# One of the four weight sums of an up unit made by an adding transfer of GpSimd's queue

## The chip, the cores and the metric

The program runs on one core of a Trainium2 chip. The core has five engines with a queue each: TensorE (PE, with its weight loads as PEld), VectorE (DVE), ScalarE (ACT), GpSimd (POOL) and SyncE (SP), which here only issues transfers. SP, ACT and GpSimd can issue transfers between the chip's memory (HBM) and the on-chip memory. The metric is the device time of one execution in microseconds (us).

## The reference, cut to what matters

The reference runs a two-layer block with attention and a mixture of experts, and then a second two-layer block. Between them they hold five plain feed-forward networks of the same shape: the dense one of the first block's first layer, and ffn1 and ffn2 in each layer of the second. All of it is float32, on 256 tokens of width 1024; the hidden width is 2816.

```
def swiglu(h, w_in, w_out):
    a, b = jnp.split(h @ w_in, 2, axis=-1)
    return (jax.nn.silu(a) * b) @ w_out

x = x + 0.5 * swiglu(rmsnorm(x, ffn1_norm), ffn1_w_in, ffn1_w_out)
...
x = x + 0.5 * swiglu(rmsnorm(x, ffn2_norm), ffn2_w_in, ffn2_w_out)
```

## The kernel before

A network is cut into units. Eleven up units (0 to 10) each multiply the tokens with 256 columns of both halves of w_in; six down loads follow. SP loads the weights of each unit, 2 MB, into one of four slots of a ring (`load`, L483): the load into a slot waits on the semaphore `unit_used`, which counts the units that TensorE has multiplied, so as unit u ends, the load of unit u+4 is issued.

Unit 0 is multiplied as it is. Units 1 to 10 use Strassen's scheme in Winograd's form: the token tiles and the weight tiles are cut in two in each direction, and seven products of half size stand in for eight. This needs sums ahead of the products. Those of the tokens are made once for a network (`sum_tokens`). Those of the weights are made for each unit by VectorE in `sum_weights`, four elementwise operations on 128 x 1024 elements:

- L1774, o[0]: second columns of the low half of the depth plus second columns of the high half
- L1776, o[2]: first minus second columns of the low half
- L1779, o[1]: o[0] minus first columns of the low half, which waits for L1774
- L1782, o[3]: first columns of the high half minus o[1], which waits for L1779

The four go into one of two buffers, `weight_sum[u % 2]`. So the sums of unit u+2 may be written only after unit u has been multiplied. TensorE's `up_unit` waits for the unit's load, for all four sums of it (`weight_sum`) and for the fold of unit u-2, and then issues its seven products, 112 matmul instructions of 128x128 in the trace (all at L647).

After a unit VectorE adds the seven products up in `fold` (L1805 to L1814, behind a copy by ScalarE at L1468), then makes the sums of the unit after next, then the gate product (L1819). That order is written out in `network_tiles`: fold(u), sum_weights(u+2), gate_unit(u). The sums of units 1 and 2 are made ahead of the loop.

GpSimd computes small square roots for the normalizations (L564, L566) and issues a few loads: the normalization rows (L591, L600), inputs of the first block (L595, L596, L603) and the second block's tables (L610). During the networks its queue stands before a root that waits for the network's result.

Of the kernel before, what the change touches and what calls it, by code (L numbers as in the profile page):

```python
# [15 lines left out]
P = 128  # L16
# [41 lines left out]
DOWN_UNITS = (FFN_STEPS + 1) // 2  # L58
FOLDS_AHEAD = 2 * 7
FFN_UNITS = FFN_STEPS + DOWN_UNITS  # L60
EXPERT_UNIT = 3 * KT * P
EXPERT_UP = 2 * KT * P
ROUND = 7
# [149 lines left out]
def build(nc, a, out):  # L213

    with ExitStack() as ctx:
# [154 lines left out]
        def attention(jobs):  # L370
# [23 lines left out]
        ffn = Signals(new, "ffn_", hidden=1, silu=2 * FFN_STEPS + 1, gated=FFN_STEPS + 1, token_sum=4, weight_sum=4 * (FFN_STEPS - 1),  # L394
                      folded=7 * (FFN_STEPS - 1), down_sum=8 * FFN_STEPS, paired=FFN_STEPS - 4, summed=7, taken=11)


# [7 lines left out]

        def up_weights(c):

            return slot(c, 2 * KT, FF_STEP).rearrange("p (m k) n -> p m k n", m=2)

        def down_weights(c0, p):  # L410

# [148 lines left out]
        def _(pool):  # L560
# [16 lines left out]
            def layernorm_root(l, n, h):  # L577
                pool.wait_ge(*f["ln_aggr"].by(l, 2 * n + h + 1))
                root(f, l, "ln_rs", 4 + 2 * n + h, rs[:, h:h + 1], mean_var[:, h:h + 1, 1], LN_EPS)

            for n, value in enumerate((-0.5, LN_EPS, RMS_EPS)):
                nc.gpsimd.memset(consts[:, 2 * HEADS * n:2 * HEADS * (n + 1)], value).then_inc(once["consts"].sem, 1)
            pool.wait_ge(*once["consts"].by(0))

            for l in range(LAYERS):
                latent_roots(l)
                if l == 0:
                    pool.wait_ge(*once["bias"].by(0))
                else:
                    pool.wait_ge(*f["x"].by(0))  # L590
                pool.dma_start(norm_rows, a["ln_mix"][l * P:(l + 1) * P, :].rearrange("p (n d) -> p n d", n=2)).then_inc(f["norm_rows"].sem, 16)  # L591
                pool.wait_ge(*f["o_sq"].by(l))
                root(f, l, "o_rs", 3, rs[:, 0:2 * HEADS], sq[:, 0:2 * HEADS], LN_EPS)
# [17 lines left out]
            for l in range(LAYERS):  # L611
                pool.wait_ge(*s["params"].by(l))
                for h in range(HALVES):
                    half_root(l, 1, h, 3 + h)
                nc.gpsimd.affine_select(out=wsT, in_=wsT, compare_op=ALU.is_ge, fill=0.0, base=0,
                                        pattern=[[0, A_GROUPS], [1, P]], channel_multiplier=-1).then_inc(s["ws"].sem, 1)
                pool.wait_ge(*s["av_sq"].by(l))
                root(s, l, "av_rs", 5, rs[:, 4:6], sq[:, 4:6], RMS_EPS)
                for n in range(2):
                    pool.wait_ge(*s["o_aggr"].by(l, 4 * n + 4))  # L620
                    root(s, l, "o_rs", 6 + n, rs[:, 8 + 4 * n:12 + 4 * n], mean_var[:, 4 + 4 * n:8 + 4 * n, 1], LN_EPS)
                for h in range(HALVES):
                    half_root(l, 2, h, 8 + h)
                for h in range(HALVES):
                    half_root(l, 3, h, 10 + h)

# [4 lines left out]
        def _(pe):  # L631
# [65 lines left out]
            def network(which, c0, turns, begin=None, finish=None):  # L697

                def whole_unit():
# [4 lines left out]
                    for h in range(1 if begin is None else HALVES):  # L704
                        tokens = slice(0, SEQ) if begin is None else slice(h * P, (h + 1) * P)
                        for i in range(2):
                            if which > DENSE and h == 0 and i == 1:
                                pe.wait_ge(*ffn["taken"].by(which - 1))
                            for m in range(2):
# [3 lines left out]
                                if begin is not None and i == m == 0:  # L713
                                    for n in range(KT):
                                        k = begin(h, n)
                                        mm = pe.matmul(o, w[:, m, k, 0:P], xT[:, k, tokens], start=n == 0, stop=n == KT - 1)  # L716
# [10 lines left out]
                def up_unit(u, q, t):  # L727

                    w, sums = up_weights(c0 + q), weight_sum[q % 2]
                    pe.wait_ge(*landed(c0 + q, t))  # L730
                    pe.wait_ge(*ffn["weight_sum"].by(which, 4 * u))
                    if q == 2:
                        pe.wait_ge(*ffn["gated"].by(which, 2))
                    pe.wait_ge(*ffn["folded"].by(which, FOLDS_AHEAD + 7 * (u - 2)))

                    def of_weights(i, kk):
                        return lambda m, k: w[:, m, kk * KT // 2 + k, i * P:(i + 1) * P]

                    def of_sums(j):
                        return lambda m, k: sums[:, j, m, k, :]  # L740
# [1000 lines left out]
        def _(dve):  # L1741
# [21 lines left out]
            def sum_weights(which, c0, turns, u, parts):  # L1763

                w, o = up_weights(c0 + u), weight_sum[u % 2]
                low, high = (slice(kk * KT // 2, (kk + 1) * KT // 2) for kk in range(2))
                first, second = slice(0, P), slice(P, 2 * P)
                before = 4 * (u - 1)
                for part in parts:
                    if part == 0:  # L1770
                        dve.wait_ge(*landed(c0 + u, turns))
                        if u > 2:
                            dve.wait_ge(unit_used, c0 + u - 1 + SLOTS * turns)
                        v.tensor_tensor(o[:, 0], w[:, :, low, second], w[:, :, high, second], ALU.add).then_inc(ffn["weight_sum"].sem, 1)  # L1774
                    elif part == 1:
                        v.tensor_tensor(o[:, 2], w[:, :, low, first], w[:, :, low, second], ALU.subtract).then_inc(ffn["weight_sum"].sem, 1)  # L1776
                    elif part == 2:
                        dve.wait_ge(*ffn["weight_sum"].by(which, before + 1))
                        v.tensor_tensor(o[:, 1], o[:, 0], w[:, :, low, first], ALU.subtract).then_inc(ffn["weight_sum"].sem, 1)  # L1779
                    else:  # L1780
                        dve.wait_ge(*ffn["weight_sum"].by(which, before + 3))
                        v.tensor_tensor(o[:, 3], w[:, :, high, first], o[:, 1], ALU.subtract).then_inc(ffn["weight_sum"].sem, 1)  # L1782

            def sum_tokens(which):

# [879 lines left out]

def network_weights(w1, w3, w2):

    ups = [np.concatenate([tiles(w1[:, i:i + FF_STEP]), tiles(w3[:, i:i + FF_STEP])], axis=1) for i in range(0, w1.shape[1], FF_STEP)]
# [99 lines left out]
```

## Time and profile before

| what | us |
|---|---|
| median of three runs (lowest, highest) | 3119.37 (3115.87, 3119.86) |
| span of the profiled execution, first to last instruction | 3114.3 |
| median less that span: what lies around it, and the spread of the runs | 5.1 |
| TensorE busy | 3077.2 (99% of the span) |
| VectorE busy | 1329.9 (43%) |
| ScalarE busy | 445.5 (14%) |
| GpSimd busy | 53.8 (2%) |

The page gives busy times, the chain of work that ended last and the costliest groups. A share of busy time is a mean over stages with different limits; where an operation of a second engine matters is read from a stage's timeline: when it ends, and when the engine that waits for it wants it. "Idle" in brackets is the engine's wait just before an instruction, with the engine whose work ended it. Times of transfers run from issue to landing.

### The profile page before, as it was taken

To read this page: it belongs to the slowest core of one execution; us is meant where nothing else is said; L and a number is where in the kernel's file an instruction comes from. 1 tells how busy PE (TensorE), PEld (TensorE's weight loads), DVE (VectorE), ACT (ScalarE), POOL (GpSimd) and SP (SyncE) were. 2 spreads that over 40 slices of the span, in tenths; PEclk is the share of its full clock that TensorE was granted. 3 is DMA by queue.
4 is the path that set the end of the run, shared out by engine and by line. 5 is a ranking of instruction groups with operands and counts; after the bars stand their busy time and mean duration, and the time that the engine had idled before them with its cause. 6 is when DMAs were issued, how large, how long until landed. Compare 5 with 4: busy or idle time off the path is not lost.

```text
span 3114.3 us, 79630 instructions
## 1 busy us (share of the span) xinstructions
PE 3077.2 (99%) x36280; PEld 2622.3 (84%) x36280; DVE 1329.9 (43%) x2672; ACT 445.5 (14%) x1080; POOL 53.8 (2%) x87
## 2 busy tenths in 40 slices
PE   9999999999999999999998999999999999999998
PEld 6686894978699999999998967898995976999894
DVE  2252566543201110111014565754665565654565
ACT  1250000042111111111111001211100001111100
POOL 0000000000000000000000000000000000000000
PEclk9999999999999999999999999999999999999999
DMA  7424443432699999999996445433544444434442
GB/s 257 151 112 162 163 162 138 186 146 102 267 413 413 426 427 427 426 426 427 427 426 264 162 156 186 154 136 136 190 162 175 163 156 176 164 136 163 157 168 88
DMA packets 63095, 714.14 MB, mean 229 GB/s; under 512 B 7568, under 2 KB 9232, under 8 KB 11888
## 3 DMA queue, kind: packets, MB, share of 16 engines
q1 hardware_dynamic: 59184, 701.52, 57.2%
q0 software_dynamic: 1152, 8.02, 0.7%
q10 hardware_dynamic: 2624, 2.65, 0.4%
q8 instruction: 102, 1.67, 0.2%
q14 instruction: 33, 0.27, 0.0%
HBM read 709.29 MB, written 1.05 MB: 228 GB/s over the span
## 4 chain that ended last, share of the span: by engine, by line
PE 96%; DVE 2%; ACT 1%; POOL 1%; issue 0%; DMA 0%; POOLq 0%; SPq 0%; DVEq 0%; ACTq 0%
PE psum L647 49%; PE psum L850 16%; PE psum L773 10%; PE psum L860 8%; PE psum L916 4%; PE psum L880 1%; PE psum L818 1%; PE psum L1289 1%; PE psum L685 1%; PE psum L681 1%; PE psum L987 1%; PE psum L825 0%; PE psum L716 0%; PE psum L1188 0%; POOL statistics L566 0%; PE psum L680 0%
## 5 line engine op out<-in xcount | busy, mean ns | idle before, releaser
L647 PE MATMUL psum<-arena,weight_ring 128*128 128x128 f32 (+1 forms) x6624 | 922.3, 299 | 0.0
L647 PEld LDWEIGHTS psum<-arena,weight_ring 128*128 128x128 f32 x6624 | 865.4, 192 | 41.2 <-issue 3.4
L850 PE MATMUL psum<-arena,weight_ring 128*64 128x80 f32 x14336 | 530.7, 233 | 4.4 <-issue 4.4
L850 PEld LDWEIGHTS psum<-arena,weight_ring 128*64 128x64 f32 x14336 | 510.5, 137 | 10.8 <-issue 10.7
L647 PE MATMUL psum<-weight_ring,arena 128*128 128x128 f32 (+4 forms) x3244 | 487.7, 308 | 0.0
L647 PEld LDWEIGHTS psum<-weight_ring,arena 128*128 128x128 f32 x3244 | 428.2, 192 | 49.4 <-issue 30.1
L1923 DVE TENSOR_TENSOR arena<-arena,psum 128x80 f32<-128x80 f32 x224 | 53.3, 238 | 692.1 <-ACT arena L1481 692.1
L860 PE MATMUL psum<-arena,weight_ring 128*64 128x80 f32 x7168 | 281.4, 233 | 0.0
L860 PEld LDWEIGHTS psum<-arena,weight_ring 128*64 128x64 f32 x7168 | 263.0, 137 | 0.0
L1481 ACT ACTIVATE arena<-psum 128x80 f32<-128x80 f32 x224 | 53.1, 237 | 644.5 <-PE psum L850 644.5
L916 PE MATMUL psum<-weight_ring,arena 128*128 128x512 f32 x320 | 138.8, 593 | 0.0
L773 PE MATMUL psum<-weight_ring,arena 128*128 128x512 f32 x270 | 135.5, 593 | 0.0
L647 PE MATMUL psum<-arena 128*128 128x128 f32 (+2 forms) x1040 | 132.1, 280 | 0.0
L1805 DVE TENSOR_TENSOR weight_ring<-weight_ring,psum 128x256 f32<-128x256 f32 x50 | 21.1, 422 | 259.6 <-ACT weight_ring L1468 259.6
L773 PE MATMUL psum<-weight_ring 128*128 128x512 f32 x260 | 125.5, 593 | 0.0
L647 PEld LDWEIGHTS psum<-arena 128*128 128x128 f32 (+1 forms) x1040 | 122.6, 185 | 1.6 <-issue 0.5
L916 PEld LDWEIGHTS psum<-weight_ring,arena 128*128 128x128 f32 x320 | 60.4, 191 | 72.2 <-issue 72.1
L773 PEld LDWEIGHTS psum<-weight_ring 128*128 128x128 f32 x260 | 49.5, 191 | 62.0 <-issue 62.0
L773 PEld LDWEIGHTS psum<-weight_ring,arena 128*128 128x128 f32 x270 | 50.7, 191 | 60.1 <-issue 60.1
L647 PE MATMUL psum<-weight_ring 128*128 128x128 f32 x800 | 97.5, 276 | 0.0
L647 PEld LDWEIGHTS psum<-weight_ring 128*128 128x128 f32 x800 | 93.4, 192 | 0.0
L773 PE MATMUL psum<-arena,weight_ring 128*128 128x512 f32 x180 | 86.2, 593 | 0.0
(301 smaller groups left out, 2428.5 us busy)
## 6 DMA issues: line engine op xcount, KB each, us to landing
weight_ring<-in_experts SPq DMA_DIRECT2D x224, 1536.0 KB, 12.8
weight_ring<-in_ffn_up SPq DMA_DIRECT2D x44, 2048.0 KB, 7.7
weight_ring<-in_second_wide SPq DMA_DIRECT2D x42, 2048.0 KB, 7.7
weight_ring<-in_first_wide SPq DMA_DIRECT2D x34, 2048.0 KB, 8.8
weight_ring<-in_ffn_down SPq DMA_DIRECT2D x20, 2048.0 KB, 7.7
weight_ring<-in_dense_up SPq DMA_DIRECT2D x11, 2048.0 KB, 8.0
weight_ring<-in_dense_down SPq DMA_DIRECT2D x5, 2048.0 KB, 7.7
weight_ring<-in_ffn_down SPq DMA_DIRECT2D x4, 1024.0 KB, 5.1
```

Of the source, the lines that this page charges most:

```text
L647: m = pe.matmul(o, lhs, rhs, start=i == 0, stop=i == len(terms) - 1)
L681: return pe.matmul(o[:, P:MAP], q[:, P:SEQ], k, start=True, stop=True)
L685: m = pe.transpose(o[:, n * P:(n + 1) * P], weights[:, n * P:(n + 1) * P], ident[:])
L773: return pe.matmul(psum[:, bank], lhs, rhs, start=p == 0, stop=p == FFN_STEPS - 1, skip_group_check=True)
L818: mm = pe.matmul(psum[g * STRIP:(g + 1) * STRIP, k // 4, k % 4 * CAP:(k % 4 + 1) * CAP], X[:, h, at:at + STRIP], slots_hot[:, h, :], start ...
L850: mm = pe.matmul(psum[g * STRIP:(g + 1) * STRIP, q % 4, m * CAP:(m + 1) * CAP], w[:, m, k, g * STRIP:(g + 1) * STRIP], chosen[:, k, :], st ...
L860: mm = pe.matmul(psum[g * STRIP:(g + 1) * STRIP, 4 + k // 4, k % 4 * CAP:(k % 4 + 1) * CAP], w[:, at:at + STRIP], hT[:, q % 4, 0:CAP], sta ...
L880: m = pe.matmul(psum[:, 2 + 2 * h + n], tokens_hot[0:CAP, h, :], expert_rows[0:CAP, n * 512:(n + 1) * 512], start=True, stop=True)
L916: m = pe.matmul(banks(jobs, name)[:, n, :], lhs[:, k, half * P:(half + 1) * P], w[:, k, :], start=k == 0, stop=k == KT - 1, skip_group_che ...
L987: m = pe.matmul(banks(J, "latent0")[:, h, :], xT[:, k, h * P:(h + 1) * P], w[:, k, :], start=k == 0, stop=k == KT - 1, skip_group_check=True)
L1481: nc.scalar.activation(sil[:, q % 2, 0:tokens], psum[:, q % 4, 0:tokens], ACT.Silu).then_inc(moe["silu"].sem, 1)
L1923: v.tensor_tensor(hT[:, q % 4, 0:tokens], sil[:, q % 2, 0:tokens], psum[:, q % 4, apart:apart + tokens], ALU.mult).then_inc(moe["gated"].s ...
```

## The change

For units 3 to 10 of each of the five networks the first sum, o[0], is no longer made by VectorE. GpSimd's queue makes it in `move_sums`: when the buffer is free, one transfer copies the second columns of the low half, 128 rows of 4 KB, from HBM into o[0]; when that has landed, a second transfer of the same size, with `accum_op` add, adds the second columns of the high half to it. VectorE's o[1] then waits for the second transfer (`moved_sum`) in place of L1774. Units 1 and 2 keep VectorE's sum (`BY_VECTOR = 2`). So that each of the four parts of a unit's weights lies in one piece of 4 KB in a row, the host arranges the weights of an up unit by quarters, and the kernel's views of a unit follow.

```
+            def move_sums(which, c0, turns, source):
+
+                for u in range(BY_VECTOR + 1, FFN_STEPS):
+                    o = weight_sum[u % 2][:, 0].rearrange("p m k n -> p (m k n)")
+                    at, rows = FF_STEP * KT // 2, source[u * P:(u + 1) * P, :]
+                    pool.wait_ge(unit_used, c0 + u - 1 + SLOTS * turns)
+                    if u > BY_VECTOR + 1:
+                        pool.wait_ge(*ffn["moved_sum"].by(which, 32 * (u - BY_VECTOR - 1)))
+                    pool.dma_start(o, rows[:, at:2 * at]).then_inc(ffn["moved_sum"].sem, 16)
+                    pool.wait_ge(*ffn["moved_sum"].by(which, 32 * (u - BY_VECTOR) - 16))
+                    pool.dma_start(o, rows[:, 3 * at:4 * at], accum_op=ALU.add).then_inc(ffn["moved_sum"].sem, 16)
...
+                if l == 0:
+                    move_sums(DENSE, DENSE_START, 0, layer_up("dense", 0))
...
+                move_sums(2 * l + 1, BLOCK2, turns, layer_up("ffn1", l))
...
+                move_sums(2 * l + 2, FFN2_START, turns, layer_up("ffn2", l))
...
-                                    mm = product([(o, w[:, m, k, i * P:(i + 1) * P], xT[:, k, tokens]) for k in range(KT)])
+                                    mm = product([(o, w[:, k // 4, i, m, k % 4, :], xT[:, k, tokens]) for k in range(KT)])
...
-                    pe.wait_ge(*ffn["weight_sum"].by(which, 4 * u))
+                    pe.wait_ge(*ffn["weight_sum"].by(which, 3 * u))
...
-                        v.tensor_tensor(o[:, 0], w[:, :, low, second], w[:, :, high, second], ALU.add).then_inc(ffn["weight_sum"].sem, 1)
+                        if by_vector:
+                            v.tensor_tensor(o[:, 0], w[:, 0, 1], w[:, 1, 1], ALU.add).then_inc(ffn["first_sum"].sem, 1)
...
-                        dve.wait_ge(*ffn["weight_sum"].by(which, before + 1))
-                        v.tensor_tensor(o[:, 1], o[:, 0], w[:, :, low, first], ALU.subtract).then_inc(ffn["weight_sum"].sem, 1)
+                        if by_vector:
+                            dve.wait_ge(*ffn["first_sum"].by(which, u))
+                        else:
+                            dve.wait_ge(*ffn["moved_sum"].by(which, 32 * (u - BY_VECTOR)))
+                        v.tensor_tensor(o[:, 1], o[:, 0], w[:, 0, 0], ALU.subtract).then_inc(ffn["weight_sum"].sem, 1)
...
+    def quarters(i):
+        return [tiles(w[q * D // 2:(q + 1) * D // 2, i + n * P:i + (n + 1) * P]) for q in range(2) for n in range(2) for w in (w1, w3)]
```

On VectorE this is the first loop step of the dense network before: the last operations of the fold of unit 1, the four sums of unit 3, the gate product and the next fold's first operation.

```order
L1812 TENSOR_TENSOR weight_ring<-weight_ring,psum 128x2x128
L1814 TENSOR_TENSOR weight_ring<-weight_ring,psum 128x2x128
L1774 TENSOR_TENSOR arena<-weight_ring 128x1024
L1776 TENSOR_TENSOR arena<-weight_ring 128x1024
L1779 TENSOR_TENSOR arena<-arena,weight_ring 128x1024
L1782 TENSOR_TENSOR arena<-weight_ring,arena 128x1024
L1819 TENSOR_TENSOR arena<-weight_ring 128x512
L1805 TENSOR_TENSOR weight_ring<-weight_ring,psum 128x256
```

The same place after the change, where the line numbers are 24 higher for the fold and the gate product; L1797, L1803 and L1806 are the three sums that stay.

```order
L1836 TENSOR_TENSOR weight_ring<-weight_ring,psum 128x2x128
L1838 TENSOR_TENSOR weight_ring<-weight_ring,psum 128x2x128
L1797 TENSOR_TENSOR arena<-weight_ring 128x1024
L1803 TENSOR_TENSOR arena<-arena,weight_ring 128x1024
L1806 TENSOR_TENSOR arena<-weight_ring,arena 128x1024
L1843 TENSOR_TENSOR arena<-weight_ring 128x512
L1829 TENSOR_TENSOR weight_ring<-weight_ring,psum 128x256
```

One operation is gone; L1803 now waits for a transfer of another queue, with the gate product and the next fold behind it.

On GpSimd's queue this stands before, around the load of the normalization rows ahead of the dense network (the roots are pairs of L564 and L566).

```order
L595 DMA arena<-in_pT 128x512
L596 DMA arena<-in_router 128x456
L564 TENSOR_TENSOR statistics<-statistics,constants 128x1
L566 TENSOR_TENSOR statistics<-statistics,constants 128x1
L564 TENSOR_TENSOR statistics<-statistics,constants 128x1
L566 TENSOR_TENSOR statistics<-statistics,constants 128x1
L600 DMA arena<-in_ln_ffn 128x2048
L564 TENSOR_TENSOR statistics<-statistics,constants 128x1
```

And after; the pair of L590 (the copy) and L592 (the adding transfer) stands eight times, once for each of units 3 to 10, before the next root.

```order
L612 DMA arena<-in_pT 128x512
L613 DMA arena<-in_router 128x456
L565 TENSOR_TENSOR statistics<-statistics,constants 128x1
L567 TENSOR_TENSOR statistics<-statistics,constants 128x1
L565 TENSOR_TENSOR statistics<-statistics,constants 128x1
L567 TENSOR_TENSOR statistics<-statistics,constants 128x1
L617 DMA arena<-in_ln_ffn 128x2048
L590 DMA arena<-in_dense_up 128x1024
L592 DMA arena<-in_dense_up 128x1024
```

Sixteen transfers of GpSimd's queue have moved in between the load of the rows and the roots that follow the network; the same is so in the four networks of the second block.

## Rows read from the trace of the kernel before

**Rows 1.** The page: busy time by engine, and the chain by engine.

```profile
PE 3077.2 (99%) x36280; PEld 2622.3 (84%) x36280; DVE 1329.9 (43%) x2672; ACT 445.5 (14%) x1080; POOL 53.8 (2%) x87
...
PE 96%; DVE 2%; ACT 1%; POOL 1%; issue 0%; DMA 0%; POOLq 0%; SPq 0%; DVEq 0%; ACTq 0%
```

**Rows 2.** Groups of VectorE: line, operation, forms, count, busy us, mean ns, idle.

```profile
L1774 DVE TENSOR_TENSOR arena<-weight_ring 128x1024 f32<-128x1024 f32 x50 | 60.9, 1218 | 1.0 <-DMA weight_ring<-in_ffn_up 1.0
```

**Rows 3.** Chain within the last network (start, us, what), and its busy times.

```profile
2914.92 75.15 PE psum L647 x673
...
2915.00:2990.00 75.00, 75.00 (x674) 75.00 (x673) 39.68 (x63) 5.40 (x11) 0.00 (x0) 1.00 0.46 169
```

**Rows 4.** Timeline of one unit of that network: start us, us, engine, line, operation.

```profile
2927.79 12.83 SPq L483 DMA_DIRECT2D weight_ring<-in_ffn_up  x2
2927.80 0.37 ACT L1468 COPY weight_ring<-psum 128x256 f32<-128x256 f32 x1 [12.12 <-PE psum L647]
2928.20 0.42 DVE L1805 TENSOR_TENSOR weight_ring<-weight_ring,psum 128x256 f32<-128x256 f32 x1 [11.73 <-ACT weight_ring L1468]
...
2930.53 1.22 DVE L1774 TENSOR_TENSOR arena<-weight_ring 128x1024 f32<-128x1024 f32 x1
...
2932.80 1.22 DVE L1779 TENSOR_TENSOR arena<-arena,weight_ring 128x1024 f32<-128x1024 f32 x1
...
2934.05 1.23 DVE L1782 TENSOR_TENSOR arena<-weight_ring,arena 128x1024 f32<-128x1024 f32 x1
2935.19 0.68 DVE L1819 TENSOR_TENSOR arena<-weight_ring 128x512 f32<-128x512 f32 x1
...
2940.30 0.37 ACT L1468 COPY weight_ring<-psum 128x256 f32<-128x256 f32 x1 [9.03 <-PE psum L647]
2940.71 0.42 DVE L1805 TENSOR_TENSOR weight_ring<-weight_ring,psum 128x256 f32<-128x256 f32 x1 [4.83 <-ACT weight_ring L1468]
```

**Rows 5.** Transfers by issuing line: queue, count, KB each, median us to landing.

```profile
weight_ring<-in_ffn_up SPq DMA_DIRECT2D x44, 2048.0 KB, 7.7
...
arena<-in_tables POOLq DMA_DIRECT2D x1, 722.0 KB, 4.8
arena<-in_pT POOLq DMA_DIRECT2D x2, 256.0 KB, 2.9
```

**Rows 6.** Timeline at 103: a load of SP and a transfer of GpSimd.

```profile
103.24 0.33 SPq L483 DMA_DIRECT2D weight_ring<-in_first_wide  x1
...
103.50 0.74 POOL L591 DMA_DIRECT2D arena<-in_ln_mix  x1 [72.95 <-DVE arena L2117]
```

**Rows 7.** Lines L591 and L483 at 103: these two transfers and their landing.

```profile
L591 POOL DMA_DIRECT2D arena<-in_ln_mix x1: 740/740/740, 103.5 to 103.5; - x1
...
DMA to landing us min/median/max: 11.0/11.0/11.0
...
L483 SPq DMA_DIRECT2D weight_ring<-in_first_wide x1: 328/328/328, 103.2 to 103.2; - x1
...
DMA to landing us min/median/max: 9.9/9.9/9.9
```

**Rows 8.** Stretch of in_pT: us, busy of each engine, clock, DMA share, GB/s.

```profile
228.00:236.00 8.00, 7.35 (x43) 6.39 (x42) 5.80 (x5) 1.78 (x5) 3.15 (x3) 1.00 0.21 64
```

**Rows 9.** Two idles of TensorE: granted clock of the stretches, and timeline.

```profile
1667.00:1676.00 9.00, 4.18 (x17) 3.71 (x18) 8.00 (x13) 2.29 (x6) 2.37 (x4) 0.50 1.01 428
...
860.00:870.00 10.00, 6.87 (x198) 6.71 (x194) 0.48 (x2) 1.76 (x3) 0.00 (x0) 1.00 1.01 423
...
866.39 3.82 PE L850 MATMUL psum<-arena,weight_ring 128*64 128x80 f32 x104 [3.13 <-issue]
...
1671.27 1.97 PE L1262 MATMUL psum<-identity,arena 128*128 128x128 f32 x8 [7.41 <-DVE arena L1994]
1673.79 3.53 PE L716 MATMUL psum<-arena,weight_ring 128*128 128x128 f32 x16 [0.55 <-ACT arena L1651]
...
1680.73 1.04 PE L1262 MATMUL psum<-identity,arena 128*128 128x128 f32 x8
...
1683.39 1.95 PE L716 MATMUL psum<-arena,weight_ring 128*128 128x128 f32 x16
```

More of the change, by code:

```diff
@@ L60 @@
 FFN_UNITS = FFN_STEPS + DOWN_UNITS
+BY_VECTOR = 2
 EXPERT_UNIT = 3 * KT * P
@@ L393, in build @@
                         y_turned=2, scattered=2, cleared=1)
-        ffn = Signals(new, "ffn_", hidden=1, silu=2 * FFN_STEPS + 1, gated=FFN_STEPS + 1, token_sum=4, weight_sum=4 * (FFN_STEPS - 1),
+        ffn = Signals(new, "ffn_", hidden=1, silu=2 * FFN_STEPS + 1, gated=FFN_STEPS + 1, token_sum=4, weight_sum=3 * (FFN_STEPS - 1), first_sum=BY_VECTOR, moved_sum=32 * (FFN_STEPS - 1 - BY_VECTOR),
                       folded=7 * (FFN_STEPS - 1), down_sum=8 * FFN_STEPS, paired=FFN_STEPS - 4, summed=7, taken=11)
@@ L406, in up_weights @@
         def up_weights(c):
-            return slot(c, 2 * KT, FF_STEP).rearrange("p (m k) n -> p m k n", m=2)
+            return slot(c, 2 * KT, FF_STEP).rearrange("p k n -> p (k n)").rearrange("p (q i m k n) -> p q i m k n", q=2, i=2, m=2, k=KT // 2)
         def down_weights(c0, p):
@@ L579, in layernorm_root, with layer_up @@
                 root(f, l, "ln_rs", 4 + 2 * n + h, rs[:, h:h + 1], mean_var[:, h:h + 1, 1], LN_EPS)
+            def move_sums(which, c0, turns, source):
[8 more added lines that the diff above has]
+                    pool.dma_start(o, rows[:, 3 * at:4 * at], accum_op=ALU.add).then_inc(ffn["moved_sum"].sem, 16)
+            def layer_up(name, l):
+                return a[name + "_up"][l * FFN_STEPS * P:(l + 1) * FFN_STEPS * P, :]
             for n, value in enumerate((-0.5, LN_EPS, RMS_EPS)):
@@ L611, in _ @@
             for l in range(LAYERS):
+                turns = l * (LAYER2 // SLOTS)
+                move_sums(2 * l + 1, BLOCK2, turns, layer_up("ffn1", l))
                 pool.wait_ge(*s["params"].by(l))
@@ L715, in whole_unit @@
                                         k = begin(h, n)
-                                        mm = pe.matmul(o, w[:, m, k, 0:P], xT[:, k, tokens], start=n == 0, stop=n == KT - 1)
+                                        mm = pe.matmul(o, w[:, k // 4, 0, m, k % 4, :], xT[:, k, tokens], start=n == 0, stop=n == KT - 1)
                                         if n == 0:
@@ L736, in of_weights @@
                     def of_weights(i, kk):
-                        return lambda m, k: w[:, m, kk * KT // 2 + k, i * P:(i + 1) * P]
+                        return lambda m, k: w[:, kk, i, m, k, :]
                     def of_sums(j):
@@ L1765, in sum_weights @@
                 w, o = up_weights(c0 + u), weight_sum[u % 2]
-                low, high = (slice(kk * KT // 2, (kk + 1) * KT // 2) for kk in range(2))
-                first, second = slice(0, P), slice(P, 2 * P)
-                before = 4 * (u - 1)
+                by_vector = u <= BY_VECTOR
                 for part in parts:
@@ L1773, in sum_weights @@
                             dve.wait_ge(unit_used, c0 + u - 1 + SLOTS * turns)
-                        v.tensor_tensor(o[:, 0], w[:, :, low, second], w[:, :, high, second], ALU.add).then_inc(ffn["weight_sum"].sem, 1)
+                        if by_vector:
+                            v.tensor_tensor(o[:, 0], w[:, 0, 1], w[:, 1, 1], ALU.add).then_inc(ffn["first_sum"].sem, 1)
                     elif part == 1:
-                        v.tensor_tensor(o[:, 2], w[:, :, low, first], w[:, :, low, second], ALU.subtract).then_inc(ffn["weight_sum"].sem, 1)
+                        v.tensor_tensor(o[:, 2], w[:, 0, 0], w[:, 0, 1], ALU.subtract).then_inc(ffn["weight_sum"].sem, 1)
                     elif part == 2:
-                        dve.wait_ge(*ffn["weight_sum"].by(which, before + 1))
-                        v.tensor_tensor(o[:, 1], o[:, 0], w[:, :, low, first], ALU.subtract).then_inc(ffn["weight_sum"].sem, 1)
-                    else:
-                        dve.wait_ge(*ffn["weight_sum"].by(which, before + 3))
-                        v.tensor_tensor(o[:, 3], w[:, :, high, first], o[:, 1], ALU.subtract).then_inc(ffn["weight_sum"].sem, 1)
+                        if by_vector:
[3 more added lines that the diff above has]
+                        v.tensor_tensor(o[:, 1], o[:, 0], w[:, 0, 0], ALU.subtract).then_inc(ffn["weight_sum"].sem, 1)
+                    else:
+                        dve.wait_ge(*ffn["weight_sum"].by(which, 3 * u - 1))
+                        v.tensor_tensor(o[:, 3], w[:, 1, 0], o[:, 1], ALU.subtract).then_inc(ffn["weight_sum"].sem, 1)
             def sum_tokens(which):
@@ L2666, in network_weights @@
 def network_weights(w1, w3, w2):
-    ups = [np.concatenate([tiles(w1[:, i:i + FF_STEP]), tiles(w3[:, i:i + FF_STEP])], axis=1) for i in range(0, w1.shape[1], FF_STEP)]
+    def quarters(i):
+        return [tiles(w[q * D // 2:(q + 1) * D // 2, i + n * P:i + (n + 1) * P]) for q in range(2) for n in range(2) for w in (w1, w3)]
+    ups = [np.concatenate(quarters(i), axis=1) for i in range(0, w1.shape[1], FF_STEP)]
     downs = np.zeros((DOWN_UNITS, P, 4 * D), np.float32)
```

## The prediction

> **What bounds the kernel now.** I read the page first: its busy times and the chain that ended last. TensorE is busy 99% of the span and holds 96% of the chain; VectorE holds 2% [rows 1]. Then the groups by line: the sum that the change takes from VectorE is L1774, 1218 ns each, 50 times [rows 2]. Then the chain within one network, 2915 to 2990: it is TensorE's products alone, 75.15 us of 75, and VectorE is busy 39.68 us of the 75 [rows 3]. So no weight sum sets the end today. Last the timeline of one unit [rows 4], which gives the budget that the change has to keep. A unit ends at 2927.79; the next ends at 2940.30 (ScalarE's L1468 starts as a unit ends), so a unit lasts **12.5 us**. VectorE's four sums for the unit after next run from 2930.53 to 2935.28 (2934.05 + 1.23), 5.0 us before TensorE wants them at 2940.30. After L1819 VectorE idles, 4.83 us before its next fold. I call E the end of unit u; everything below is counted from E, and TensorE starts unit u+2 at E + 12.5 at the earliest.
>
> **What goes.** Units 3 to 10 of five networks: 40 runs of L1774, 40 x 1.218 = 48.7 us of VectorE. All of it lies beside TensorE's products and ends 5.0 us ahead of need [rows 3, 4]: worth 0. The new layout of an up unit in memory keeps 128 adjacent columns for each weight tile and the same 2 MB per load; I cost it at 0, the cover being the same: TensorE's loads of weights run below its products.
>
> **What comes.** For each of the 40 units GpSimd's queue issues a copy of 512 KB from HBM into the sum's buffer and, when it has landed, a second transfer of 512 KB that adds to it. The pair may start only at E, since the buffer is free when unit u has been multiplied. VectorE can make its second and fourth sums only after both have landed: L1779 and L1782 take 2932.80 to 2935.28, 2.5 us [rows 4]. With 0.1 us for each of four hand-overs (an estimate from rows 4, where the fold begins 0.03 us after ScalarE's copy and SP issues in the moment the unit ends), unit u+2 can start at
>
> X = 0.1 + copy + 0.1 + add + 0.1 + 2.5 + 0.1 after E.
>
> There is no stall while copy + add is at most 12.5 - 2.9 = **9.6 us**.
>
> **The copy.** The same semaphore count that frees the buffer makes SP issue a 2 MB load at 2927.79 [rows 4], which alone takes 7.7 us to land [rows 5]. So copy and load always start together. One row shows just this: SP issued a 2 MB load at 103.24, GpSimd a transfer of 1024 KB at 103.50 [rows 6]. GpSimd's landed after 11.0 us and SP's after 9.9 [rows 7]. In a quiet stretch (64 GB/s, 0.21 of the DMA engines [rows 8]) GpSimd's 256 KB took 2.9 us, and 722 KB took 4.8 [rows 5]: (4.8 - 2.9) / 466 KB = 0.0041 us per KB. So 512 KB would take 2.9 + 256 x 0.0041 = 3.9 us quiet, and beside a load 11.0 - 512 x 0.0041 = **8.9 us**. Ends: 3.9 and 11.0. I take 8.9, because the row with the same two issues is the nearest.
>
> **The adding transfer.** No row shows one. It starts about 9 us after E, when the load has landed or nearly so; so it is quiet. It must read what stands in the buffer besides the source. Lower end: a quiet copy, 3.9 us. Twice the bytes, 1024 KB quiet: 2.9 + 768 x 0.0041 = 6.0. Upper end: the busy row, 11.0. I take **6.0**.
>
> A rule bears on this. The Trainium skill, "Collectives: The Full Stack", section "The bandwidth ceiling: the fold count and why AG ≠ RS ≠ AR", says that a reducing transfer runs at about half a copy's rate because it reads two sources. With the fixed 2.0 us and 436 GB/s of "DMA: Bandwidth & Descriptors" (section "Anatomy of one DMA — SWDGE (gpsimd) path") that would be 2.0 + 1,048,576 / 436,000 = 4.4 us, an estimate from these pages; no run here shows it yet. By it, copy + add would be 13.3 and the loss 20 x 3.7 = 74 us in place of what follows.
>
> **The sum.** copy + add = 14.9, X = 17.8, so unit u+2 starts 17.8 - 12.5 = 5.3 us late. That stall does not fall on each unit in full. Units u+2 and u+3 use two buffers; while unit u+2 waits, the pair for u+3 is on its way, for its buffer came free at E + 12.5. Two units take 12.5 + 17.8 = 30.3 us in place of 25.0, whether the 5.3 falls on one of them or on both. Four pairs in a network, five networks: 20 x 5.3 = **106 us**. GpSimd's queue is in order, so pairs of transfers also queue behind each other: 0.2 + 14.9 = 15.1 us each, and 30.3 for two units just holds two. From there on the queue itself would be the bound.
>
> What waits behind the new waits: on VectorE the fourth sum, the gate product L1819 and the next fold. The fold of unit u+1 then starts at about E + 18.5 in place of E + 12.9; TensorE needs it for unit u+3, at E + 30.3, so it costs nothing. On GpSimd the square roots of the next normalization stand behind the last pair; they need the network's result, which comes later. SP's loads are issued up to four units ahead, so 2 us more on each is hidden.
>
> The profiled execution spans 3114.3 us; the median of the runs is 3119.4, 5.1 more. 3114.3 + 106 = 3220 in the span, **3225** as a median.
>
> **The rivals.**
> *The transfers hide (not slower).* If the copy's packets pass before or between SP's without much delay, copy and add cost the quiet 3.9 each, 7.8 together, under the 9.6 that decide: X = 10.7, no stall, 3119. For it: TensorE's 5 us of slack and DMA engines that are about half idle here (0.46 in 2915 to 2990 [rows 3]). Against it: the row of 11.0 us, with the very same neighbour. The Trainium skill would have it so: "DMA: Bandwidth & Descriptors", same section, gives 2.0 us + bytes / 436 GB/s for a transfer of this queue, 3.2 us for 512 KB, 6.4 for two; by the same fit 1024 KB take 4.4 us, and the trace has 11.0 beside a load, so it does not agree there. In between, every us above 9.6 costs 20 us.
>
> *TensorE's clock falls in the stalls.* In an idle of 7.41 us that ended at 1671.27 the granted clock came down: 0.50 from 1667 to 1676, the 1.2 GHz level; an idle of 3.13 us ending at 866.39 left it at 1.00 [rows 9]. A stall of 5.3 lies between. After the fall eight transposes took 1.97 us against 1.04 and sixteen products 3.53 against 1.95 [rows 9]: 2.5 us lost. With 20 stalls of 5.3 that is up to 50 us on top: 3275. It needs the stall to fall on one unit of a pair; split in two halves of 2.6 it would stay below the idle that did nothing.
>
> *The adding transfer is slow and GpSimd's queue becomes the bound.* At the upper end 11.0 the pair takes 0.2 + 8.9 + 11.0 = 20.1 us; the queue is in order, so a unit takes 20.1 in place of 12.5: 40 x 7.6 = 304 us, 3423. It decides from copy + add = 14.9 up, where my sum stands, so a slower add costs 40 us per us. With both upper ends it is 40 x 9.7 = 388, 3507.
>
> *VectorE's relief reaches the end (faster).* At most 48.7 us, 3071. Against it: VectorE idles 4.83 us in each unit and the chain of a network has no VectorE in it [rows 3, 4].
>
> **How the numbers follow.** Forecast, 3150 to 3270: 0.52. Clock on top, 3240 to 3300: 0.15. Slow add: 0.12. Transfers hidden: 0.17, of which 0.10 with no difference that a measurement of this kernel can tell (0.2%, 6 us) and 0.07 with a small rest up to 3150. Faster: 0.04. So slower 0.52 + 0.15 + 0.12 + 0.07 = 0.86, same 0.10, faster 0.04. The range 3130 to 3360 leaves out the fully hidden and the faster case (0.14) below and the slowest part of the slow add (0.05) above.
>
> **What would show it.** TensorE idle before the first product of units 3 to 10, released by VectorE's fourth sum (now L1806), about 106 us in all; VectorE idle before L1803, released by a transfer of GpSimd's queue; the copy landing near 9 us and the adding transfer near 6; SP's loads of up units landing 1 to 2 us later than 7.7. Wrong if L1803 finds its sum landed before 9.6 us after a unit's end (the copy passed the load), or if the stalls come to 7 us on every unit (the queue is the bound), or if the granted clock shows 0.50 within the networks.

## The result and the profile after

The changed kernel takes 3274.43 us (median; 3273.99 to 3278.01) and the kernel before 3117.95 (3115.87 to 3119.86). The ratio is 1.0506, with a 95% interval from 1.0491 to 1.0521: **slower by 5%, about 157 us**. The profiled execution took 3274.77 us and spans 3273.0, against 3114.3 before.

The page: busy times by engine, the chain by engine, the products and VectorE's second sum (busy us, mean ns, idle before them), and the loads and transfers (count, KB, median us to landing).

```profile
PE 3126.8 (96%) x36280; PEld 2666.5 (81%) x36280; DVE 1286.4 (39%) x2632; ACT 446.7 (14%) x1080; POOL 110.8 (3%) x167
...
PE 87%; DMA 7%; DVE 3%; issue 2%; ACT 1%; POOL 1%; POOLq 0%; SPq 0%; DVEq 0%; ACTq 0%
...
L669 PE MATMUL psum<-arena,weight_ring 128*128 128x128 f32 (+1 forms) x6624 | 956.9, 306 | 107.3 <-DVE arena L1806 81.6
L1803 DVE TENSOR_TENSOR arena<-arena,weight_ring 128x1024 f32<-128x1024 f32 x50 | 61.2, 1224 | 349.7 <-DMA arena<-in_ffn_up 280.8
...
weight_ring<-in_ffn_up SPq DMA_DIRECT2D x44, 2048.0 KB, 8.3
...
arena<-in_ffn_up POOLq DMA_DIRECT2D x64, 512.0 KB, 5.9
```

Against [rows 1] TensorE is busy 49.6 us **longer** (3126.8 against 3077.2) with the same 36280 products. It is idle for 146.2 us of its span, against 37.1 before. The two differences, 49.6 and 109.1, are the whole 158.7 of the span. Nearly all of the added idle stands in one row, 107.3 us ahead of L669, where there was none before. VectorE is busy 43.5 us less, which is worth nothing. The chain, 96% TensorE before, now holds 7% of transfers. VectorE's second sum (L1803) sits idle 349.7 us waiting for GpSimd's queue.

The waits of the products (engine, line, releaser: us in all, times, longest).

```profile
PE psum L669 <- DVE arena L1806: 81.6, 15, 6.7
...
PE psum L669 <- issue: 25.8, 5, 5.4
```

That is 15 + 5 = 20 waits, 107.4 us, **5.4 us each**: one for every two units that got a transfer, not one for each unit. (At five of them the profile names no releaser.)

The timeline of such a pair of units in the last network: start us, us, engine, line, operation, and in brackets the idle before it.

```profile
3052.99 32.98 SPq L484 DMA_DIRECT2D weight_ring<-in_ffn_up  x3
3053.00 0.37 ACT L1490 COPY weight_ring<-psum 128x256 f32<-128x256 f32 x1 [12.12 <-PE psum L669]
3053.26 0.63 POOL L590 DMA_DIRECT2D arena<-in_ffn_up  x1 [23.76 <-PE psum L669]
...
3062.21 0.88 POOL L592 DMA_DIRECT2D arena<-in_ffn_up  x1 [8.31 <-DMA arena<-in_ffn_up]
...
3065.51 0.37 ACT L1490 COPY weight_ring<-psum 128x256 f32<-128x256 f32 x1 [9.03 <-PE psum L669]
...
3068.03 1.22 DVE L1803 TENSOR_TENSOR arena<-arena,weight_ring 128x1024 f32<-128x1024 f32 x1 [11.08 <-DMA arena<-in_ffn_up]
...
3068.55 0.55 POOL L590 DMA_DIRECT2D arena<-in_ffn_up  x1 [5.46 <-DMA arena<-in_ffn_up]
...
3070.65 3.78 PE L669 MATMUL psum<-arena,weight_ring 128*128 128x128 f32 x16 [5.17 <-DVE arena L1806]
...
3085.91 0.55 POOL L590 DMA_DIRECT2D arena<-in_ffn_up  x1 [9.96 <-PE psum L669]
```

Read it against [rows 4]. A unit ends at 3053.00, and in that moment SP issues a load and GpSimd the copy (L590). At 3062.21 the copy has landed and the adding transfer (L592) starts; its sum is there when L1803 starts, at 3068.03. TensorE has been through with the unit between since 3065.5 and starts at 3070.65. Before, it went on at once.

The same place by stretches: us, busy of TensorE, weight loads, VectorE, ScalarE and GpSimd, granted clock, share of the DMA engines, GB/s.

```profile
3065.50:3070.60 5.10, 0.00 (x0) 0.00 (x0) 2.54 (x3) 0.37 (x1) 0.55 (x1) 0.79 1.02 339
3070.70:3075.00 4.30, 4.30 (x20) 4.30 (x21) 3.87 (x9) 0.63 (x1) 0.00 (x0) 0.50 0.66 274
3076.50:3085.00 8.50, 8.50 (x78) 8.50 (x77) 3.05 (x3) 0.00 (x0) 0.00 (x0) 1.00 0.40 62
```

In the 5 us of idle the granted clock comes down. Behind it stands 0.50, the 1.2 GHz level, and the first sixteen products take 3.78 us; by 3076.5 the clock is back at 1.00, the 2.4 GHz level. The unit that starts at 3070.65 is through at 3085.6, after 15.0 us in place of 12.5. Over the twenty stalls the unit behind them takes 14.2 to 15.7 us, 2.5 more than 12.5 on the average, and 20 x 2.5 are the 49.6 us.

### The profile page after: what moved, and what is told of

It is laid out like the page before. It is cut to its first block, busy times and chain, and to the rows that moved or that the text cites. A ratio compares the mean times of both kernels' runs of the same rounds, so it can differ in the third digit from the quotient of the medians.

```text
span 3273.0 us, 79705 instructions
## 1 busy us (share of the span) xinstructions
PE 3126.8 (96%) x36280; PEld 2666.5 (81%) x36280; DVE 1286.4 (39%) x2632; ACT 446.7 (14%) x1080; POOL 110.8 (3%) x167
## 4 chain that ended last, share of the span: by engine, by line
PE 87%; DMA 7%; DVE 3%; issue 2%; ACT 1%; POOL 1%; POOLq 0%; SPq 0%; DVEq 0%; ACTq 0%
PE psum L669 43%; PE psum L872 15%; PE psum L795 10%; PE psum L882 8%; DMA arena<-in_ffn_up 5%; PE psum L938 4%; DMA arena<-in_dense_up 1%; PE psum L902 1%; PE psum L840 1%; PE psum L1311 1%; PE psum L707 1%; DVE arena L1803 1%; DVE arena L1806 1%; PE psum L703 1%; PE psum L1009 0%
## 5 line engine op out<-in xcount | busy, mean ns | idle before, releaser
L669 PE MATMUL psum<-arena,weight_ring 128*128 128x128 f32 (+1 forms) x6624 | 956.9, 306 | 107.3 <-DVE arena L1806 81.6
L669 PEld LDWEIGHTS psum<-arena,weight_ring 128*128 128x128 f32 x6624 | 895.9, 198 | 152.9 <-issue 114.4
L669 PE MATMUL psum<-weight_ring,arena 128*128 128x128 f32 (+4 forms) x3244 | 499.7, 313 | 0.0
L669 PEld LDWEIGHTS psum<-weight_ring,arena 128*128 128x128 f32 x3244 | 441.3, 197 | 49.8 <-issue 30.2
L1803 DVE TENSOR_TENSOR arena<-arena,weight_ring 128x1024 f32<-128x1024 f32 x50 | 61.2, 1224 | 349.7 <-DMA arena<-in_ffn_up 280.8
L669 PE MATMUL psum<-arena 128*128 128x128 f32 (+2 forms) x1040 | 132.1, 280 | 0.0
L669 PEld LDWEIGHTS psum<-arena 128*128 128x128 f32 (+1 forms) x1040 | 122.6, 185 | 1.6 <-issue 0.5
L938 PEld LDWEIGHTS psum<-weight_ring,arena 128*128 128x128 f32 x320 | 60.3, 190 | 72.3 <-issue 72.2
L795 PEld LDWEIGHTS psum<-weight_ring,arena 128*128 128x128 f32 x270 | 50.6, 190 | 60.3 <-issue 60.3
L669 PE MATMUL psum<-weight_ring 128*128 128x128 f32 x800 | 97.5, 275 | 0.0
L669 PEld LDWEIGHTS psum<-weight_ring 128*128 128x128 f32 x800 | 93.3, 192 | 0.0
L565 POOL TENSOR_TENSOR statistics<-statistics,constants 128x1 f32<-128x1 f32 (+3 forms) x34 | 10.1, 297 | 2375.3 <-DVE statistics L2232 1070.0
```

Of the source, the lines that this page charges most:

```text
L669: m = pe.matmul(o, lhs, rhs, start=i == 0, stop=i == len(terms) - 1)
L795: return pe.matmul(psum[:, bank], lhs, rhs, start=p == 0, stop=p == FFN_STEPS - 1, skip_group_check=True)
L938: m = pe.matmul(banks(jobs, name)[:, n, :], lhs[:, k, half * P:(half + 1) * P], w[:, k, :], start=k == 0, stop=k == KT - 1, skip_group_che ...
L1803: v.tensor_tensor(o[:, 1], o[:, 0], w[:, 0, 0], ALU.subtract).then_inc(ffn["weight_sum"].sem, 1)
```

## The experiments

Two questions stood open. Is it the transfers' waiting that costs, and does the clock make the rest? And which of the remedies that the theory offers (a buffer more, a load that starts later) takes the stall away? Each run is a single execution beside one of the kernel before, which took 3115.65 to 3117.24 in them, so a difference of two or three us says nothing. The losses below are against the execution of the kernel before that stands beside each.

**The layout alone.**

```
-BY_VECTOR = 2
+MOVED = ()          # VectorE makes every sum; the new views stay
...
```

> The new layout of the up units' weights alone: VectorE makes all four sums of every unit, GpSimd's queue moves nothing. Theory (the loss is the late sum of units 3 to 10, 107 us of idle TensorE, and the half clock after each idle, about 50 us): 3118, like before. Rival (the quarters in memory cost something in the loads or in TensorE's reads): part of the 156 us stays, above 3130.

Measured: 3115.76 against 3116.66. The loads land as before.

```profile
weight_ring<-in_ffn_up SPq DMA_DIRECT2D x44, 2048.0 KB, 7.8
```

The new layout costs nothing; all of the loss is in the transfers and what follows from them.

**Only every other unit.**

```
-BY_VECTOR = 2
+MOVED = (4, 6, 8, 10)     # units 3, 5, 7, 9 are VectorE's again
...
```

> Only units 4, 6, 8 and 10 of each network get the moved sum; VectorE makes it for the others: 20 pairs of transfers in place of 40. Theory (two units cost 12.5 + X whether one or both of them wait, and each pair now starts together with SP's load): still 20 idles of about 5.3 us, each followed by half clock: 3274, no gain from half the transfers. Rival (each pair of transfers costs its share): half of 156, 3196.

Measured: 3273.38 against 3116.66, the same loss as with all eight units. The stall of one unit of its last network, the products' waits, and the landing times of the copy and of the adding transfer:

```profile
3083.55 3.78 PE L669 MATMUL psum<-arena,weight_ring 128*128 128x128 f32 x16 [5.18 <-DVE arena L1806]
...
PE psum L669 <- DVE arena L1806: 81.1, 15, 6.9
...
DMA to landing us min/median/max: 8.5/8.7/10.5
...
DMA to landing us min/median/max: 5.5/5.8/6.3
```

Half of the transfers, and the same loss. So the price goes by the pair of units, as the prediction had it: what is paid is the time from a unit's end to the same buffer's next start, and in the changed kernel the other unit's transfers cost nothing on top.

**The copy without the adding transfer.** The fourth quarter is not added, so part of the sum is missing.

```
-pool.wait_ge(... 32 * (u - BY_VECTOR) - 16)
-pool.dma_start(o, rows[:, 3 * at:4 * at], accum_op=ALU.add).then_inc(...)
```

> The adding transfer is left out (the high half is missing from this sum); the copy stays, for all 40 units, and starts beside SP's load as before. Theory: the copy lands 8.8 to 10.0 us after a unit's end, at or just under the 9.6 to 9.7 that decide, so TensorE idles next to nothing: 3118 to 3125, granted clock 1.00 within the networks. Rival (what costs is the traffic of the transfers beside the loads): 40 of 80 transfers, some 78 us, 3196.

Measured: 3120.71 against 3116.66. One unit (timeline), the copy's landing, a stretch of the last network in the columns of the stretches above, and TensorE's start behind the longest of the copies, in the dense network:

```profile
2932.03 0.61 POOL L590 DMA_DIRECT2D arena<-in_ffn_up  x1 [23.76 <-PE psum L667]
...
2940.53 1.22 DVE L1801 TENSOR_TENSOR arena<-arena,weight_ring 128x1024 f32<-128x1024 f32 x1 [4.83 <-DMA arena<-in_ffn_up]
2941.79 1.22 DVE L1804 TENSOR_TENSOR arena<-weight_ring,arena 128x1024 f32<-128x1024 f32 x1
...
2944.27 0.37 ACT L1488 COPY weight_ring<-psum 128x256 f32<-128x256 f32 x1 [9.03 <-PE psum L667]
...
DMA to landing us min/median/max: 8.5/8.7/10.2
...
2915.00:2990.00 75.00, 75.00 (x674) 75.00 (x674) 35.31 (x59) 5.78 (x12) 2.72 (x5) 1.00 0.54 203
...
381.10 2.05 PE L667 MATMUL psum<-arena,weight_ring 128*128 128x128 f32 x16 [0.67 <-DVE arena L1804]
```

Copies that land in 8.7 us (the median of forty) leave TensorE busy 75.00 us of 75. VectorE's last sum ends at 2943.0 and the unit wants it at 2944.27: 1.2 us to spare, where the limit of 9.6 less 8.7 would leave 0.9. The limit shows itself behind the few copies that exceed it: behind the longest, 10.24 us, TensorE waited 0.67, and behind three of 9.87 to 10.00 it waited 0.31 to 0.40 (a fifth, of 10.04, comes right after such a wait and cost nothing). Each wait is within 0.05 us of what the copy took above 9.6. The threshold of the prediction stands, and most copies alone are under it.

**TensorE kept at work in the stalls.** Twenty idle products into an unused part of PSUM stand ahead of the wait for the sums, in units 3, 5, 7 and 9.

```
...
+if u in (3, 5, 7, 9):
+    for n in range(20):
+        pe.matmul(psum[:, 4 * (1 - q % 2) + 3, 256:256 + P], w[:, 0, 0, 0, n % 4, :], xT[:, n % 4, 0:P], start=True, stop=True)
 pe.wait_ge(*ffn["weight_sum"].by(which, 3 * u))
```

> As after, but in units 3, 5, 7 and 9 TensorE makes 20 idle products (4.5 us, into columns of a PSUM bank that nothing reads) between the wait for the fold and the wait for the sums; TensorE's loop over units 1 to 8 is written out. Theory (the second part of the loss is the clock, which falls because TensorE idles 5 us): the granted clock stays 1.00 in the networks, the sums are as late as before: 3118 + 107 = 3225. Rival (the products after a stall are slow for another reason, such as the transfers' traffic): 3274, clock or not.

Measured: 3246.84 against 3116.66, between the two numbers. The mean clock of the span, and the timeline over one pair of units (L1806 is the sum that waits for the adding transfer):

```profile
core 0: 3245.1 us, clock 0.996
...
3031.69 0.63 POOL L590 DMA_DIRECT2D arena<-in_ffn_up  x1 [23.76 <-PE psum L669]
...
3043.73 4.63 PE L758 MATMUL psum<-arena,weight_ring 128*128 128x128 f32 x40
...
3046.99 0.55 POOL L590 DMA_DIRECT2D arena<-in_ffn_up  x1 [5.67 <-DMA arena<-in_ffn_up]
...
3049.01 2.05 PE L669 MATMUL psum<-arena,weight_ring 128*128 128x128 f32 x16 [0.64 <-DVE arena L1809]
...
3060.12 1.23 DVE L1806 TENSOR_TENSOR arena<-arena,weight_ring 128x1024 f32<-128x1024 f32 x1 [7.12 <-DMA arena<-in_ffn_up]
...
3062.07 0.55 POOL L590 DMA_DIRECT2D arena<-in_ffn_up  x1 [7.11 <-PE psum L669]
3062.76 2.02 PE L669 MATMUL psum<-arena,weight_ring 128*128 128x128 f32 x16 [0.98 <-DVE arena L1809]
```

The idle products (the row counts 40) fill 4.63 us and 0.64 are left: 5.27, the stall that the prediction worked out. Sixteen products take 2.05 us and not 3.78, so with TensorE kept at work the clock stays (0.996 against 0.980). Within the networks it fell in two places only, at waits of 2.00 and 3.10 us that the idle products had not filled.

The loss is 130.2 us in place of 156.5, 26 less and not 50. The last row says why: now the **other** unit of the pair waits as well, 0.98 us. Its copy is issued only at 3046.99, 15.3 us after the first pair's (3031.69), because it stands behind the first adding transfer in GpSimd's queue. The sum has landed at 3060.12, VectorE needs 2.5 us more, and TensorE has been free since 3061.8. In the changed kernel the second copy was as late (3068.55 after 3053.26), but the slow products kept TensorE 2.5 us longer at the unit between: a pair of units lasted 32.7 us (3053.26 to 3085.91 above) and not 30.4 (3031.69 to 3062.07), and the wait was hidden. The queue is not full here. The second pair took 13.1 us (3046.99 to 3060.12), and the next copy waits for TensorE until 3062.07.

**The same, with only every other unit moved.**

```
+MOVED = (4, 6, 8, 10)
...
+if u in MOVED:           # the same twenty idle products, in these units
```

> Only units 4, 6, 8 and 10 get the moved sum, and TensorE makes 20 idle products in each of them ahead of the wait for the sums, so that its clock holds; its loop over units 1 to 8 is written out. Theory (with all eight units moved and the clock held the loss was 130 us and not 106, because GpSimd's queue, 15.2 us for each pair of transfers, makes every other unit wait about 1 us as well; with four units moved the queue has time): 20 stalls of 5.2, 104 to 106 us, 3223. Rival (the 24 us come from the idle products, or each late sum is later than that with the clock held): 3247.

Measured: 3230.50 against 3115.65. The clock, the products' row of the page, and one stall:

```profile
core 0: 3228.7 us, clock 0.998
...
L669 PE MATMUL psum<-arena,weight_ring 128*128 128x128 f32 (+1 forms) x6624 | 924.4, 299 | 18.9 <-DVE arena L1809 18.9
...
3045.08 4.63 PE L758 MATMUL psum<-arena,weight_ring 128*128 128x128 f32 x40
...
3050.51 2.05 PE L669 MATMUL psum<-arena,weight_ring 128*128 128x128 f32 x16 [0.80 <-DVE arena L1809]
```

The loss is 114.9 us, of which the stalls are 20 x 4.63 + 18.9 = 111.5, 5.6 us each. From the 130.2 of the run before, 15.3 are gone with the other four units' transfers. In that run the other units' waits of half a us and more were 17 and made 18 us; here there are none, so those waits came from the first pair ahead in GpSimd's queue. Beside the run with every other unit moved and no idle products, whose loss was 156.7, 42 us are gone with the slow clock.

**A third buffer.** The sum gets a place of its own in turn, so that its transfers may start one unit earlier.

```
+first_sums = [weight_sum[1][:, 0], view(24, KT * P, ...), weight_sum[0][:, 0]]
...
-pool.wait_ge(unit_used, c0 + u - 1 + SLOTS * turns)
+pool.wait_ge(unit_used, c0 + u - 2 + SLOTS * turns)
```

> A third buffer for this one sum, used in turn, so that a pair of transfers may start one unit (12.5 us) earlier; all 80 transfers stay; TensorE's loop over units 1 to 8 is written out. Theory (the transfers cost nothing as long as the sum is in time): no idle, clock 1.00, 3118. Rival (GpSimd's queue is the bound: copy beside a load 8.9, add 5.8, 0.3 between, 15.0 us for each unit of 12.5): 40 x 2.5 = 100 us, 3218. Second rival (traffic): 3274.

Measured: 3181.11 against 3117.24, 64 us of loss left: above the hidden case and below a queue at 15.1 us on each unit. Waits of the copies and of the products, the landing of the adding transfer, and a piece of the timeline:

```profile
POOL arena L591 <- DMA arena<-in_ffn_up: 195.2, 26, 11.3
...
PE psum L670 <- issue: 41.1, 24, 3.9
...
DMA to landing us min/median/max: 5.4/6.1/11.9
...
3031.14 0.86 POOL L593 DMA_DIRECT2D arena<-in_ffn_up  x1 [3.89 <-DMA arena<-in_ffn_up]
...
3042.22 1.23 DVE L1804 TENSOR_TENSOR arena<-arena,weight_ring 128x1024 f32<-128x1024 f32 x1 [9.15 <-DMA arena<-in_ffn_up]
3042.74 0.55 POOL L591 DMA_DIRECT2D arena<-in_ffn_up  x1 [10.73 <-DMA arena<-in_ffn_up]
```

Of 32 copies of the four later networks 26 now wait for the adding transfer ahead of them in the queue, not for a buffer. With the buffer's wait gone the queue is the bound, in part of the units: TensorE still has idles of up to 3.9 us, 41.1 in all, and is busy 21.5 us longer (3098.7 against 3077.2), as the clock falls behind some of them (0.992 over the span). The adding transfer no longer runs in quiet: issued at 3031.14 it is through at 3042.2, 11 us.

**A later load.** SP holds each load until the pair of transfers ahead of it has landed, to leave the copy alone.

```
+if BY_VECTOR < u - 2 < FFN_STEPS:
+    sp.wait_ge(*ffn["moved_sum"].by(which, 32 * (u - 2 - BY_VECTOR)))
```

> SP's load that starts as a unit ends now waits until the pair of transfers that starts at the same time has landed; all else as after. It takes the load away from beside the copy. Theory (the copy takes 8.8 to 10.0 us only because SP's load started 0.27 us before it): the copy lands in 3.9 us, X = 0.3 + 3.9 + 5.8 + 2.7 = 12.7, idle 0.2 each: 3118 to 3125. If the copy lands no faster than the 5.7 us of the units whose copy started 3 us behind a load: X = 14.5, idle 2.0 on every second unit, 20 x 2.0 = 40, clock kept: 3158. Rival (the copy's time is its own, load or not): 3274.

Measured: 3230.18 against 3117.24, none of the three numbers expected. Held in this way the load is not out of the way: the transfers fill nearly the whole time, so a load that waits for one pair starts just ahead of the next pair's copy. Only the first pair of a network had the DMA engines to itself. The landing of that copy in the dense network, and of a later one:

```profile
DMA to landing us min/median/max: 4.6/4.6/4.6
...
DMA to landing us min/median/max: 8.5/8.5/8.5
```

This is the plainest row on the contention: the same copy takes **4.6 us alone and 8.5 beside a load** (the first copies of the five networks took 4.2 to 4.8). The run spread the stall over both units of a pair, and that answers another question. Two stalls of nearly equal length with the products behind them, the stretches that hold their clock, and a longer stall from a later network:

```profile
414.85 2.05 PE L677 MATMUL psum<-arena,weight_ring 128*128 128x128 f32 x16 [2.04 <-DVE arena L1814]
...
429.62 2.67 PE L677 MATMUL psum<-arena,weight_ring 128*128 128x128 f32 x16 [2.00 <-DVE arena L1814]
...
412.00:430.00 18.00, 13.95 (x123) 13.58 (x122) 9.46 (x14) 1.38 (x3) 1.95 (x3) 1.00 0.68 206
...
431.00:434.20 3.20, 3.20 (x17) 3.20 (x16) 2.54 (x6) 0.63 (x1) 0.00 (x0) 0.50 0.99 417
...
2286.19 2.05 PE L677 MATMUL psum<-arena,weight_ring 128*128 128x128 f32 x16 [2.67 <-DVE arena L1814]
```

Behind 2.04 us of idle the clock stayed at 1.00; behind 2.00 us it fell to 0.50; and behind 2.67 us it stayed again, with sixteen products in 2.05 us. TensorE is busy 3117.2 us in this run, 40.0 more than before the change, so short stalls too can let the clock fall.

**The traffic alone.** All eight units' transfers run, into a spare buffer that nobody reads, and VectorE makes every sum.

```
-o = weight_sum[u % 2][:, 0].rearrange("p m k n -> p (m k n)")
+o = view(24, KT * P)
...
-by_vector = u <= BY_VECTOR
+by_vector = True
...
```

> VectorE makes all four sums as before the change; GpSimd's queue issues the same 80 transfers at the same points into a spare 4 KB of each partition that nothing reads. Theory (the transfers cost nothing by their traffic): 3118, clock 1.00, VectorE's operations of unchanged length. Rival (the traffic slows TensorE's or VectorE's reads, or SP's loads come late): above 3130, up to 3274.

Measured: 3120.24 against 3117.24. A stretch of the last network, the loads, and the adding transfer's landing:

```profile
2930.00:3000.00 70.00, 70.00 (x629) 70.00 (x628) 45.57 (x72) 5.67 (x12) 7.07 (x10) 1.00 0.77 247
...
weight_ring<-in_ffn_up SPq DMA_DIRECT2D x44, 2048.0 KB, 9.3
...
DMA to landing us min/median/max: 5.3/5.9/10.7
```

TensorE is busy 70.00 us of 70 at full clock, with the DMA engines at 0.77 and the loads landing 1.6 us later than before. The bytes cost some 3 us, which is no more than the spread of the kernel before (3115.87 to 3119.86); the wait for them, and the clock behind it, costs the other 153.5 of the 156.5. Without the waits not every copy of this run stands beside a load; in the run with the copies alone they did, at 4.1 us in all.

## Why the prediction was right and wrong

**What was removed** was worth nothing, as said: VectorE is busy 43.5 us less (48.7 had been put down), and TensorE did not start a product earlier. The layout cost nothing either.

**The stall held.** The copy beside a load was put at 8.9 and landed after 8.5 to 10.0 us in the twenty stalled units; the adding transfer was put at 6.0 and took 5.8. The hand-overs were put at 0.1 each; GpSimd's two were 0.26 and 0.30 in the unit shown, and what they had too little the copy had too much (8.95 from its issue to the next, 3053.26 to 3062.21, is a landing after 8.65 and a hand-over of 0.30). X, counted from the unit's end to TensorE's start, was put at 17.8 and is 3070.65 - 3053.00 = 17.65. The stall was put at 5.3 per two units, 106 us; the rows have 5.4 and 107.3. The extrapolation from one row with the same two issues [rows 7] was what made it: the quiet rows would have given 3.9 for each transfer and no stall at all. It was partly luck that it fitted so well, as the 2.1 us for the smaller size were taken off a busy row at the slope of quiet rows.

On the adding transfer the rows now decide. Alone, the copy of 512 KB took 4.2 to 4.8 us, and the adding transfer, which runs when the load is through, 5.8 (the median), about 1.3 times as long. The Trainium skill, "Collectives: The Full Stack", section "The bandwidth ceiling: the fold count and why AG ≠ RS ≠ AR", puts the reducing step of a ring at about half the rate of its copying step. The direction agrees, but the 4.4 us that the prediction worked out by it, and the loss of 74 us with it, were too small. The Trainium skill, "DMA: Bandwidth & Descriptors", section "Anatomy of one DMA — SWDGE (gpsimd) path", gives 3.2 us for such a copy by its fit, an estimate. The measured 4.2 to 4.8 decide, and beside a load it is 8.5.

**The step that failed is the clock.** The forecast left TensorE at 2.4 GHz and gave the case of the falling clock 0.15. That case is what happened, at its own price: 20 x 2.5 = 50 us on top, 3275; measured 49.6 of longer products and 3274.4. That the average is again 2.5 is partly luck: the prediction had it from products behind one idle of 7.41 us, and here single stalls cost between 1.7 and 3.2 us of slow products. Two things in the working were wrong there.

First, the place of the stall. The prediction said that two units take 30.3 us "whether the 5.3 falls on one of them or on both" and left it there. Its own 15.1 us for every pair of transfers would have split it: the second pair through at E + 30.2, the other unit's sums 2.6 later, and TensorE there at E + 30.3, so from there on waits of 2.5 and 2.8 in turn. What undoes this is that "copy and load always start together" holds for the first unit of a pair only. The second copy stands behind the first pair's adding transfer, is issued 3 us after its load (3068.55 against 3065.5), and lands after 5.7 to 6.7 us. So the second pair is shorter, its sums come in time in the changed kernel, and the whole stall falls on one unit. Then 5.3 us is the number to hold against the two idles of [rows 9], 3.13 and 7.41.

Second, the comfort that halves of 2.6 would stay below the idle that did nothing. The idle of 3.13 was a single row. With the load held, the clock fell behind an idle of 2.00 us and not behind idles of 2.04 and 2.67. The length of an idle alone does not say what the clock will do. In the changed kernel it fell in all twenty stalls.

The prediction's own sign for this is there too: it would be wrong "if the granted clock shows 0.50 within the networks", and 3070.70 to 3075.00 lies in the last of them.

**A smaller step.** SP's loads were to land 1 to 2 us later than 7.7; the median is 8.3, 0.6 later.

**The queue was named, but as the wrong kind of limit.** The prediction gave each pair of transfers 15.1 us in GpSimd's queue, 30.3 for two units, so that the queue would just be full. The first pair took 15.3, but the second 13.1 (3046.99 to 3060.12 in the run with idle products), and the queue had time to spare. What it costs is order: the second copy starts behind the first pair, and its sum is late for its own unit once the clock is kept. In the changed kernel the slow products hid that. So the two surcharges don't add up: the clock costs 49.6 us of products, but giving it back returned 26 with all eight units moved, and 42 with four, where no second pair stands behind the first.

**The rivals that fell.** The transfers were not hidden: the copy did not pass the load. VectorE's relief reached no end. The slow adding transfer did not come, in this kernel; in the run with a third buffer, where it ran beside loads, it took up to 11.9 us, a little above the upper end of 11.0 that the prediction had taken from [rows 7]. There the queue was the bound in part of the units, as that rival had it.

**Open.** What sets apart the idle of 2.00 us from those of 2.04 and 2.67 was not settled; the activity of TensorE in the microseconds before them was not varied alone. Nor was it tried to split the copy into smaller transfers, or to issue it ahead of SP's load at the unit's end. No run beats the kernel before, and none had much to win: there TensorE is busy 75 us of 75 within a network [rows 3].

## What to carry to other kernels

Before work is moved from an idle engine to transfers, count the time from the moment its buffer comes free to the moment it is needed, with the transfers priced beside the load that the same event starts: here 8.7 + 5.8 against 9.6. Where that does not fit, find on which unit the stall falls, and expect to pay TensorE's clock on top of it, here 2.5 us behind each stall of 5.4. And what slow products hide, here a second sum that is late because its transfers stand in line behind the first pair, comes out when the clock is kept.

## What the runs showed of the hardware that was not expected

- A 512 KB copy of GpSimd's queue took 4.2 to 4.8 us alone and 8.5 to 10.0 beside a 2 MB load issued just ahead of it; the adding transfer 5.8 in quiet, up to 11.9 beside a load.
- Idles of TensorE of 2.04 and 2.00 us, 15 us apart in one network, left the clock at 1.00 and at 0.50; one of 2.67 us left it at 1.00.
- Twenty idle products in a stall of 5.3 us kept the clock in all twenty stalls of one run and but for two falls in the other (0.998 and 0.996 over the span, against 0.980).
- Forty pairs of transfers, 42 MB more from HBM, cost some 3 us while nobody waited for them, no more than the spread of the kernel before.
